# Residual loads of the last two tiles moved to another buffer, and the first weight loads released earlier

## The diff under test

The x tiles of the last two output tiles are loaded into a buffer of the `hT` pool, the one that the third pass has used, through a small view class; the loads are planned 56 us after the base of the last pass. All weights but the low-rank ones now wait for the first x tile, not for the second, and so do the four x tiles that GpSimd's queue loads; the constants `cb` move behind them in the same queue. The value weights go behind gate chunks 2 and 3 and the four chunks of the first quarter of the convolution. The small load of `idp` is issued by ScalarE's queue.

```diff
+class _Part:
+    def __init__(self, buf, R, lo, hi):
+        self.buf, self.R, self.lo, self.hi = buf, R, lo, hi
+        self.r = R[0]
+    @property
+    def t(self):
+        return self.buf.t[:].rearrange("p k n -> p (k n)").bitcast(F32)[:, self.lo:self.hi]
...
-            dma("sp", lambda e: e.dma_start(out=idp.t[:], in_=idp_d), idp.slot, [], [idf.r, prm.r], -1, 84 * KB)
+            dma("act", lambda e: e.dma_start(out=idp.t[:], in_=idp_d), idp.slot, [], [idf.r, prm.r], -1, 84 * KB)
...
-            cb2 = _Slot(cbf.t, "cb2")
-            dma("pool", lambda e: e.dma_start(out=cbf.t[:, 128:CBW], in_=cb_d[:, 128:CBW]), cb2, [], [R_cb], 1, 320 * KB)
...
-            seq = ["lr", C_G, C_G + 1, C_K, C_K + 1, C_Q, C_Q + 1, "v", C_G + 2, C_G + 3] + list(range(C_CONV, NCH)) + ["o0", "o1"]
+            seq = ["lr", C_G, C_G + 1, C_K, C_K + 1, C_Q, C_Q + 1, C_G + 2, C_G + 3] + list(range(C_CONV, C_CONV + 4)) + ["v"] + list(range(C_CONV + 4, NCH)) + ["o0", "o1"]
+            cb2 = _Slot(cbf.t, "cb2")
+            dma("pool", lambda e: e.dma_start(out=cbf.t[:, 128:CBW], in_=cb_d[:, 128:CBW]), cb2, [], [R_cb], 6, 320 * KB, after=x_ops[0:1])
...
-                hold = x_ops[1:2] if k else ()
+                hold = x_ops[0:1] if k else ()
...
-                             rel=0.0 if early else rel, cost=0.65 if early else 0.5, after=x_ops[1:2] if early else ()))
+                             rel=0.0 if early else rel, cost=0.65 if early else 0.5, after=x_ops[0:1] if early else ()))
...
-        def out_tile_last(lhs, parts, m_res, r0, key):
-            xb = X.new(4)
-            dma("sp", lambda e: e.dma_start(out=xb.t[:], in_=x_all[r0:r0 + 128, :]), _Late(xb), [], xb.R, key - 14, 512 * KB, rel=key - 14)
+        def out_tile_last(lhs, parts, m_res, r0, key, xb):
...
+            if last:
+                hb = HT.new(5)
+                late = [_Part(hb, hb.R[0:1], 0, 1024), _Part(hb, hb.R[1:5], 1024, 2048)]
+                for k, xb in enumerate(late):
+                    dma("sp", lambda e, k=k, xb=xb: e.dma_start(out=xb.t, in_=x_all[r0 + 256 + 128 * k:r0 + 384 + 128 * k, :]), _Slot(None, "xl%d" % k),
+                        [], xb.R, base + 56 + k, 512 * KB, rel=base + 56.0)
...
-                    out_tile_last(lhs, parts, [m.r], r0 + t * 128, base + 70 + 6 * t)
+                    out_tile_last(lhs, parts, [m.r], r0 + t * 128, base + 70 + 6 * t, late[1])
...
-                             xb=kept[t] if i == 0 else None, port_free=last and t == 2)
+                             xb=kept[t] if i == 0 else late[0] if last and t == 2 else None, port_free=last and t == 2)
```

More of the change, by code:

```diff
@@ L666, in out_tile @@
                    1.28, [xb.r, st.r, fgb.r], [xb.r], key + 3)
-                dma("sp", lambda e: e.dma_start(out=y_d[r0:r0 + rows, :], in_=xb.t[0:rows, :]), _Late(xb), [xb.r], [], key + 4,
+                dma("sp", lambda e: e.dma_start(out=y_d[r0:r0 + rows, :], in_=xb.t[0:rows, :]), _Slot(None, "yt2"), [xb.r], [], key + 4,
                     rows * 4 * KB, out=True)
```

## The computation

```
h = rmsnorm(x, norm_gain)
q, k, v, g_gla, gk_lr, u, b_gate, c_gate, g_conv = split(h @ w_in)
gk = log_sigmoid(gk_lr @ w_gk_up + b_gk) / 16
o, S_new = gla_chunked(q * 64**-0.5, k, v, gk, S0)
o = rmsnorm(o, gla_norm_gain) * silu(g_gla)
hc = c_gate * u
yc = b_gate * conv3(concat(conv0, hc)) * silu(g_conv)
out = x + concat(o, yc) @ w_out
y = rmsnorm(out, final_norm_gain)
```

## The kernel as it stood

| what | value |
|---|---|
| time, median of 3 runs | 325.1 us (324.98 to 325.58) |
| the profiled execution, its own time | 326.75 us |
| span of its slowest core, as profiled | 324.4 us |
| spans of the eight cores | 319.6 to 324.4 us |
| TensorE (PE) busy | 297.2 us, 92% |
| VectorE (DVE) / ScalarE (ACT) / GpSimd (POOL) busy | 70% / 59% / 30% |
| chain that ended last | PE 84%, DMA 8%, issue 2%, ACT 2%, DVE 2% |
| granted TensorE clock, mean of the slowest core | 0.99 |

### Its profile

One profiled execution on the slowest core, in us unless ns is written; L12 is line 12 of the kernel. 1 busy time (PEld: TensorE's weight loads), 2 busy tenths in 40 slices (PEclk: granted clock), 3 DMA queues, 4 the chain that ended last, 5 costly groups with the idle time before them and its releaser, 6 DMA issues.

```text
span 324.4 us, 6087 instructions; the slowest of 8 cores (319.6 to 324.4 us)
## 1 busy us (share of the span) xinstructions
PE 297.2 (92%) x1882; PEld 150.8 (46%) x1882; DVE 227.4 (70%) x368; ACT 190.7 (59%) x412; POOL 97.0 (30%) x106
## 2 busy tenths in 40 slices
PE   0289999999999999999998899999999999999980
PEld 0284445544445556554443444555444445554450
DVE  4366348887878948988966774898947625787643
ACT  2619374674686556687336955967359336564174
POOL 1695001151240220342216325123223320331051
PEclk9999999999999999999999999999999999999995
DMA  6899999997232043458868745732621111002246
GB/s 144 193 160 165 162 168 173 225 171 234 77 129 67 2 129 133 88 146 180 132 179 188 268 129 179 211 65 69 162 65 67 65 65 67 2 1 83 85 118 251
DMA packets 28782, 42.11 MB, mean 130 GB/s; under 512 B 10056, under 2 KB 18896, under 8 KB 28368
## 3 DMA queue, kind: packets, MB, share of 16 engines
q1 hardware_dynamic: 23856, 29.72, 32.3%
q0 software_dynamic: 4752, 11.77, 21.4%
q10 hardware_dynamic: 144, 0.26, 0.2%
HBM read 38.36 MB, written 10.95 MB: 152 GB/s over the span
## 4 chain that ended last, share of the span: by engine, by line
PE 84%; DMA 8%; issue 2%; ACT 2%; DVE 2%; POOL 0%; SPq 0%; DVEq 0%; ACTq 0%; POOLq 0%
PE ps L640 46%; PE ps L650 17%; PE ps L812 8%; DMA X<-x_all 6%; DMA w_in_bf<-w_in_l 2%; PE ps L962 2%; PE ps L636 1%; PE ps L616 1%; PE ps L835 1%; PE ps L879 1%; PE ps L872 1%; PE ps L868 1%; PE ps L827 1%; PE ps L1113 1%; PE ps L802 1%
## 5 line engine op out<-in xcount | busy, mean ns | idle before, releaser
L640 PE MATMUL ps<-hT,w_in_bf 128*128 128x512 bf16 x752 | 172.4, 379 | 1.7 <-ACT f L757 1.4
L640 PEld LDWEIGHTS ps<-hT,w_in_bf 128*128 128x128 bf16 x752 | 71.6, 98 | 82.7 <-issue 3.9
L670 POOL TENSOR_TENSOR X<-X,fg_sb 128x1024 f32<-128x1024 f32 x15 | 36.4, 2431 | 86.0 <-ACT xs L575 49.9
L575 ACT ACTIVATE xs<-X 128x1024 bf16<-128x1024 f32 x33 | 34.8, 1054 | 31.3 <-DVE X L659 22.2
L659 DVE TENSOR_TENSOR X<-ps,X 128x512 f32<-128x512 f32 x32 | 21.7, 688 | 24.0 <-PE ps L650 19.3
L627 ACT ACTIVATE f<-ps 128x512 f32<-128x512 f32 (+1 forms) x34 | 19.6, 581 | 30.7 <-PE ps L640 24.7
L650 PE MATMUL ps<-w_out_bf,mixC 128*128 128x512 bf16 (+1 forms) x136 | 35.5, 366 | 0.0
L650 PE MATMUL ps<-w_out_bf,mixG 128*128 128x512 bf16 (+1 forms) x136 | 33.2, 367 | 0.0
L812 PE MATMUL ps<-w_v_bf,hT 128*128 128x512 bf16 x128 | 29.6, 379 | 0.4 <-ACT f L767 0.4
L629 ACT ACTIVATE f<-f 128x512 f32<-128x512 f32 (+1 forms) x34 | 20.9, 615 | 1.4
L628 ACT ACTIVATE f<-f 128x512 f32<-128x512 f32 (+1 forms) x34 | 20.9, 617 | 1.4
(11 more groups left out here) (166 smaller groups left out, 440.9 us busy)
## 6 DMA issues: line engine op xcount, KB each, us to landing
X<-x_all SPq DMA_DIRECT2D x26, 512.0 KB, 4.4
y<-X SPq DMA_DIRECT2D x15, 512.0 KB, 2.7
w_in_bf<-w_in_l POOLq DMA_DIRECT2D x24, 256.0 KB, 22.7
X<-x_all POOLq DMA_DIRECT2D x4, 512.0 KB, 24.6
w_out_bf<-w_out_l POOLq DMA_DIRECT2D x2, 1024.0 KB, 46.6
X<-gla_in SPq DMA_DIRECT2D x8, 256.0 KB, 5.7
gla_s<-X SPq DMA_DIRECT2D x8, 256.0 KB, 3.8
w_v_bf<-w_v_l POOLq DMA_DIRECT2D x1, 1024.0 KB, 15.1
```

What stands on the lines that cost most here:

```text
L575: op("act", lambda e: e.activation(out=junk.t[:], in_=src.t[:], func=AF.Square, accum_out=st.t[:, 0:1]), 1.15, [src.r], [junk.r, st.r], ke ...
L640: op("pe", lambda e: [e.matmul(out=bank.t[:], lhsT=w_in_bf[:, c, kc, :], rhs=hT.t[:, kc, :], start=(kc == 0), stop=(kc == KC - 1)) for kc ...
L670: op("pool", lambda e: e.tensor_tensor(out=xb.t[:], in0=xb.t[:], in1=fgb.t[:], op=ALU.mult), 2.4, [xb.r, fgb.r], [xb.r], key + 2, fill)
```

## Forecast, written ahead of the run

The prediction took TensorE, 92% busy, as the bound, so only the start of its dense stretch and what follows its last matmul count: 325.1 - 2.2 (end) - 1.7 (start) = 321.2 us, range 319.0 to 323.8 us.

## Measured

The kernel now needs 1.4% less time.

The changed kernel takes 321.96 us (median of 9 runs, 321.47 to 324.29). The kernel before took 326.47 us in its 9 runs (324.98 to 328.62, the first three of them those stated above). The ratio is 0.9864, with a 95% interval of 0.9828 to 0.9899: 1.4%, about 4.4 us, where the prediction's sum had 3.9 us.

The account below looks back on a forecast made before the run.

Parts of the forecast that it names:

- the prediction's sum: Whole kernel: 325.1 us less 2.2 us at the end and 1.7 us at the start, giving 321.2 us.
- 2.2 us at the end: After the last matmuls: gain from requesting the last residual earlier, taken between 1.5 and almost 3 us.
- 1.7 us at the start: First weight loads: gain from releasing weights by the first x tile, 1.7 us of a possible 4.
- this tile needs no slot of the X pool, so the load can go out earlier: Last tile's residual: freed from the X pool, its load can go out tens of microseconds earlier.
- The 1.28 us normalization of the tile before: VectorE at the end, from 315.34 us: if it stays ahead of the last add, only 1.5 us are gained.
- the path priced at almost 3 us: VectorE at the end: the last adds go ahead of the previous tile's normalization, gaining almost 3 us.
- should leave some 4 us sooner: Start: weights, issued at 11.21 us, leave some 4 us sooner when released by the first x tile.
- Moving the value weights costs nothing: Start: placing value weights later is free if the quarter of the convolution fills TensorE meanwhile; no gain counted.
- The two ends: Start and end of TensorE's busy span: gains of 1.7 and 2.2 us, simply added.
- The way to a slower kernel: Start: weights delay x tiles by 2 us or more, TensorE waits 3 us more for banks; 327 us, slower 0.08.

Follow-up runs that it names:

- the first four experiments: Kernel before with only the end changed (other buffer 0.9893, earlier request 0.9939); changed kernel with old end (0.9984), or with weights held for second x tile (0.9842).

## Afterwards

### Why the prediction was right in size and half right in its reasons

The forecast was 321.2 us, as 2.2 us at the end and 1.7 us at the start; 321.96 us were measured. Against the kernel before in the same runs (326.47 us) about 4.4 us were gained, where the sum had 3.9 us. In the profiled executions the end gave 2.25 us, the start 1.3 us, and 0.7 us came from the slowest core, which stands closer to the mean of the eight, a term that the prediction does not have. So the time was right, in part by luck, and the mechanism named for each end was wrong in part.

**The main cause: the last residual is requested earlier.** The stretch from the start of the last matmul row to the end of the span fell from 9.84 to 7.59 us in the mean of eight cores, 2.25 of the 4.4 us. With the end of the change alone it fell to 7.48 us. The prediction took 2.2 us, from a load that landed at 317.06 us when the matmuls were over at about 315.2 us, and that reading was right.

**The step "this tile needs no slot of the X pool, so the load can go out earlier" was wrong in its reason.** With the residual left in an X slot and only the planned request moved 8 us forward, the last stretch was 7.46 us, the same as with the other buffer. A slot was free; the load had been held by its own planned time, a wait for a matmul: SyncE's queue stood 2.6 us for a matmul of the output projection before it issued the load at 312.65 us. That could have been read from the queue's own waits in the trace before.

**The 1.28 us normalization of the tile before gave way, and the 2.2 us were hit by splitting the difference.** The prediction gave 1.5 us if the normalization stayed ahead of the last add and almost 3 if the adds went first, and took the middle. The adds did go first (313.32 us, the normalization at 314.05 us). On the slowest cores they were over 4.08 us after the start of the last matmul row before (four adds from 317.15 us, 1.42 us long) and 1.64 us after: 2.4 us gained, not almost 3, since two adds of 0.75 us together still stand behind the last matmul. From the last add to the end of the span it took 0.2 us more than before (6.03 against 5.83 us). So the path priced at almost 3 us was the one taken, and it gave 2.2 us.

**The start: 1.7 us were forecast and 1.3 us measured, and not for the reason given.** The prediction had them from the release of the weights by the first x tile, which "should leave some 4 us sooner". They left 3.0 us sooner in the mean of the cores (6.90 instead of 9.93 us), but their first matmul came only 1.3 us sooner (15.16 instead of 16.48 us). With the weights held for the second x tile again they left at 8.51 us and took less time to land (the quickest of the first loads 5.8 to 6.7 us on the eight cores, against 7.8 to 8.5 us), and the first matmul came at 15.18 us, the same; that kernel took 322.64 us, at a ratio of 0.9842 (0.9758 to 0.9926) to the kernel before against 0.9864 with the release. So the release brought nothing that could be seen. The Trainium skill ("DMA: Bandwidth & Descriptors", section "Queues, rings and completion order") has each DMA engine go round its queues packet by packet; that the weights take longer when they are issued sooner, while x tiles are still on their way, agrees with it: 8.26 us from issue to the first matmul against 6.67 us when they were issued 1.6 us later. That the x tiles are what slowed them is argued, not shown by a run of its own.

**What moved the start** were two small loads that the prediction did not price: the constants went behind the first weights, and the small parameter load to another queue, and the x tiles came sooner (the second one's statistics started at 8.20 us instead of 9.48 us with these moves and the old release). With them, but with the value weights in their old place, the matmuls that follow the first x tiles one by one ended 2.0 us sooner (21.66 instead of 23.66 us). Which of the two loads counts was not tried.

**"Moving the value weights costs nothing" missed what they are worth.** With small loads and end changed and the value weights in their old place, the ratio was 0.9953: the early start was lost to 1.5 us of idle time between 24 and 60 us (0.1 us with the value weights moved), to idle times of 3.4 and 4.0 us on two cores at the start of the third pass (0.9 to 1.2 us with the value weights moved), and to a fall of the granted clock to 0.81 on two other cores. With the value weights moved but the small loads in their place, the ratio was 0.9918, no more than the end gives alone (0.9893 and 0.9939). Both together bring the last matmul row about 1 us forward (311.2 us, against 312.1 and 312.3 us in the two kernels with only the end changed). What the move does is mostly not the landing of the weights: of the 1.5 us only 0.4 us in the mean were a wait for the value weights, about 1 us a wait for a tile that VectorE writes. At the start of the third pass, over 100 us after the value weights had landed, VectorE waits for residual tiles in every kernel with the old place (1.3 to 5.4 us) and in none with the new one. That points to the new order of later instructions and loads that the scheduler makes of the move; no run changes that order alone.

**The two ends do not add up as the sum assumed.** With the start changed and the end left, the kernel took 327.5 us, a ratio of 0.9984: the request of the last residual stood behind the last matmul, and the last stretch was 12.55 us. The gain at the start was had only in kernels in which the request was moved too.

**The way to a slower kernel** named x tiles crowded out by weights and TensorE waiting some 3 us more for banks, at 327 us. The first did not come: the fourth tile's statistics started at 12.93 us instead of 14.54 us on the slowest core. Nor did 3 us of waits: TensorE's mean idle time rose by 0.9 us from 60 to 100 us, mostly for the transposed x tiles and for `w_out`, and fell elsewhere. The waits that did appear, with the small loads moved and the value weights left, were for a tile that VectorE writes, for the value weights and, through VectorE, for residual tiles.

### What to carry to other kernels

When a load is late, ask first what held its issue: a buffer, a queue or a planned release. A release tied to a fixed time of a plan has to be looked at again whenever the work before it becomes faster, or the gain is lost behind it. A transfer that is sent sooner need not land sooner: here weights issued 1.6 us sooner gained nothing, while moving two small transfers from ahead of the first ones needed gained 2.0 us at the start. And when the slowest of eight cores sets the time, compare all cores: a mean can hide two cores that stand idle for 3.4 and 4.0 us.

### What was not expected of the hardware

The granted TensorE clock fell from 1.00 to about 0.81 of full speed (2.4 GHz) for up to 15 us near the start, on pairs of neighbouring cores of a die and not on the others. In the kernel with the end and the small loads changed, core 0, with 1.1 us of idle TensorE in the first of these stretches (columns: stretch, us, then busy us and count of PE, PEld, DVE, ACT and POOL, granted clock, DMA share, GB/s):

```profile
25.00:30.00 5.00, 3.91 (x25) 1.93 (x23) 5.00 (x7) 3.30 (x8) 2.65 (x6) 0.95 0.96 150
30.00:35.00 5.00, 5.00 (x21) 2.07 (x19) 1.59 (x3) 2.34 (x4) 0.00 (x0) 0.81 1.09 174
35.00:40.00 5.00, 5.00 (x21) 2.07 (x19) 0.00 (x0) 1.17 (x2) 0.00 (x0) 0.81 1.09 164
```

Core 2 of the same die, with 1.5 us of idle time in the same stretch, kept its clock:

```profile
25.00:30.00 5.00, 3.46 (x22) 1.54 (x19) 4.97 (x8) 3.20 (x8) 2.92 (x6) 1.00 0.99 157
30.00:35.00 5.00, 3.67 (x17) 1.74 (x19) 0.93 (x2) 1.19 (x3) 0.00 (x0) 1.00 1.07 172
35.00:40.00 5.00, 5.00 (x25) 2.29 (x24) 0.00 (x0) 1.74 (x3) 0.00 (x0) 1.00 1.08 158
```

Such dips between 25 and 50 us, worth an estimated 0.7 to 2.9 us of TensorE's time on each core they hit (its busy time there times what is missing of the clock), appear in seven of the eight profiled executions of this study, always on both cores of a pair (0 and 1, 2 and 3, and so on), and in none of the cores of the changed kernel's. In the kernel before, they cost an estimated 0.4 us in the mean of the eight cores, which may be part of the 1.3 us put down to the start; but the changed kernel with its weights held for the second x tile lost as much to them, and its last matmul row started as early (311.13 us).

One profiled execution each can't show that the change prevents them. The mean clocks of the other runs say a little more. In the nine runs of the changed kernel no core was below 0.992, in 18 runs of the kernel before, taken beside the first four experiments, they went down to 0.982, and in 13 of these 18 the slowest core was below 0.99, though only 38 of all 144 cores were. So the time of the kernel before is mostly set by a core with a lower clock, and this goes with its larger distance between the slowest core and the mean. Such a mean does not tell where the clock fell: with the start alone changed and a last stretch of 12.55 us it was 0.983 to 0.990 on every core. What starts the dips stays open.

Elsewhere the clock fell to 0.50, the lower of its levels (1.2 GHz). In the kernel with the end and the small loads changed, core 5 is busy for 0.93 of the 4 us from 177 to 181 us, at the start of its third pass, and its clock falls at the end of them (same columns):

```profile
179.00:180.00 1.00, 0.38 (x1) 0.10 (x1) 0.68 (x2) 0.89 (x1) 0.00 (x0) 1.00 0.95 282
180.00:181.00 1.00, 0.02 (x1) 0.05 (x2) 0.00 (x0) 1.00 (x4) 0.60 (x1) 0.66 1.13 353
181.00:182.00 1.00, 1.00 (x3) 0.39 (x4) 0.62 (x1) 1.00 (x3) 1.00 (x1) 0.50 1.12 398
182.00:183.00 1.00, 1.00 (x3) 0.30 (x2) 1.00 (x2) 1.00 (x3) 0.77 (x1) 0.50 1.05 426
```

Core 7, the other one with the long idle time, shows the same 1 us later, and no other core does there. The stall so cost more than its idle time, by an estimated 1.4 and 1.7 us on these two cores.
